# Expert weights in three transfers of 4 MB in place of six of 2 MB

## The chip, the cores and the metric

The kernel runs on one core of one Trainium2 chip. The metric is the device time of one execution, in microseconds (us). A core has engines that run side by side: TensorE (PE; its weight loads are PEld), VectorE (DVE), ScalarE (ACT), GpSimd (POOL) and SyncE (SP), which only issues transfers here. Sixteen DMA engines move data between HBM and the on-chip memory (SBUF), which has 128 partitions. Engines wait for each other, and for transfers, on semaphores.

## The reference

It is one decoder block over 512 tokens of width 1024, in float32. A mixing part comes first: a normalisation, a projection, a causal convolution of 31 taps and a sliding-window attention, both gated and added to the residual stream. A mixture of experts follows, and it is what the change is about:

```python
logits = (t @ w_router + b_router).astype(F32)
top_val, top_idx = lax.top_k(logits, TOP_K)          # 4 of 32 experts for each token
gate = jax.nn.softmax(top_val, axis=-1)
...
h = xb @ w_mlp1[e] + b_mlp1[e]                       # rows of expert e; w_mlp1[e] is 1024 x 2048
glu, lin = jnp.split(h, 2, axis=-1)
glu = jnp.minimum(glu, SWIGLU_LIMIT)
lin = jnp.clip(lin, -SWIGLU_LIMIT, SWIGLU_LIMIT)
a = glu * jax.nn.sigmoid(SWIGLU_ALPHA * glu) * (lin + 1)
return a @ w_mlp2[e] + b_mlp2[e]                     # w_mlp2[e] is 1024 x 1024
```

The experts' outputs, weighted by the gate, are added for each token; a last normalisation ends the block.

## The kernel before

Up to about 500 us the mixing part runs, with its own weights in chunks of 512 KB (rows of 4 KB per partition). Then the experts are gone through one after the other, in a loop that every engine runs for itself (`moe_sync`, `moe_tensor`, `moe_vector`, `moe_scalar`, `moe_gpsimd`); the engines meet at semaphores. How many rows an expert has decides whether two or three groups of 32 rows are worked on (`work(i, NG - 1)` or `work(i, NG)`): a narrow expert has up to 64 rows, a wide one up to 96. An order made on the chip has experts 0 wide, 1 and 2 narrow, then wide and narrow in turn from 3 to 28, then 29 to 31 narrow.

**Weights.** An expert's weights are 12 MB: 8 MB of `w1` (eight blocks k of 128 input channels, 8 KB per partition each) and 4 MB of `w2`. There is room for one expert: `t.w1` is 64 KB and `t.w2` 32 KB per partition. SyncE (loop at L1002 to L1009) refills it piece by piece with the next expert's weights: four transfers of `w1`, two blocks k each (L1006), and two of `w2` (L1009). Each is 2 MB, 16 KB on end in HBM for each partition. Each waits until TensorE has used the same piece for the expert at work (`s_w1used`, `s_w2used`), and all stand in one queue, in order. The first expert's weights are loaded earlier (L227, L229, and L996 for the last piece of `w1`).

**TensorE** (`work`): the first product (`up`, L1136) for k = 0 to 3 over all groups, with a wait for a piece of `w1` ahead of every second k (L1178) and a count of `s_w1used` behind it; between them a small dispatch product (L1111) for a later expert, and then a bias product (L1120). Then, group by group, k = 4 to 7; only the last group counts these pieces as used. Ahead of the last group of a wide expert, or after both groups of a narrow one, `turn_act(i, 0)` transposes the first group's activation (L1148), for which VectorE must be done with it. Then `turn` (L1129) transposes the next expert's rows, and `down` makes the second product (L1162) for each group; the first group waits for each half of `w2`, and the last counts each half as used.

**VectorE** finds a later expert's rows and slots, waits for the landing of the last expert's scatter (`dve.wait_ge(t.s_scat, i * 16)`, then L1393, which writes the next scatter's indices), and only then does bias, clamp and product of the expert at work, group by group (L1293 to L1302). ScalarE makes the sigmoid in between (L1082) and scales the second product's output into `ysb` (L1094).

**GpSimd** issues two indirect transfers per expert, in its own DMA queue (q0; SyncE's is q1): a gather of a later expert's rows of `u2` (L1029, an index for each of 128 partitions, 4 KB a row), once TensorE has transposed the rows that stood in the buffer; and the scatter of this expert's rows to `y_rows` (L1053, 96 rows of 4 KB). Indices out of bounds are skipped.

After the last expert's turn three loads of `y_rows` (L1016, rows of 4 KB, issued from 1482 us on while the last weights are still in the queue), four smaller ones (L1021), sums, the normalisation and the output close the kernel.

Of the kernel before, what the change touches and what calls it, by code (L numbers as in the profile page):

```python
# [30 lines left out]
P = 128  # L31
# [19 lines left out]
NG = CAP // G  # L51
K_EACH = 4
PAIRS = KB // 2
FC = 256
LIMIT = 7.0
ALPHA = 1.702
# [134 lines left out]
def program(nc, t, moe):  # L191
# [5 lines left out]
    with nc.Block() as block:  # L197

        @block.sync
        def _(sp):  # L200
            for q in range(4):
                sp.dma_start(t.xT[:, 2 * q:2 * q + 2, :], t.d_xT[:, 2 * q:2 * q + 2, :]).then_inc(t.s_xT[q], 16)

            for s in range(NSLOT):
                sp.dma_start(t.wring[:, s, :], t.d_dense[s]).then_inc(t.s_w[s], 16)
                if s == 1:
                    sp.dma_start(t.kf[:, :], t.d_kf).then_inc(t.s_kf, 16)
            with sp.Fori(1, C_KV // NSLOT) as r:
                for s in range(NSLOT):
                    sp.wait_ge(t.s_prod, (r - 1) * NSLOT + s + 1)  # L210
                    sp.dma_start(t.wring[:, s, :], t.d_dense[bass.ds(r * NSLOT + s, 1)].rearrange("a p n -> (a p) n")).then_inc(t.s_w[s], 16)
            for n in range(C_KV, C_GATE + NSLOT):
                if n not in SKIP:
                    if n - NSLOT not in SKIP:
                        sp.wait_ge(t.s_prod, used(n - NSLOT))
                    sp.dma_start(t.wring[:, n % NSLOT, :], t.d_dense[n]).then_inc(t.s_w[n % NSLOT], 16)
            with sp.Fori(C_GATE // NSLOT + 1, N_CHUNK // NSLOT) as r:
                for s in range(NSLOT):
                    sp.wait_ge(t.s_prod, (r - 1) * NSLOT + s - 1)
                    sp.dma_start(t.wring[:, s, :], t.d_dense[bass.ds(r * NSLOT + s, 1)].rearrange("a p n -> (a p) n")).then_inc(t.s_w[s], 16)  # L220

            sp.wait_ge(t.s_prod, used(C_WOUT - 1))
            sp.dma_start(t.h[:, :, :], t.d_x.rearrange("(a p) d -> p a d", p=P)).then_inc(t.s_x, 16)

            sp.wait_ge(t.s_merge, 2 * KB)
            for q in range(PAIRS - 1):
                sp.dma_start(t.w1[:, 2 * q:2 * q + 2, :], t.d_w1[0, q]).then_inc(t.s_w1[q], 16)  # L227
            for q in range(2):
                sp.dma_start(t.w2[:, 2 * q:2 * q + 2, :, :], t.d_w2[0, q]).then_inc(t.s_w2[q], 16)  # L229

            for j in range(TT):
                sp.wait_ge(t.s_u2, j + 1)
                sp.dma_start(t.d_u2[j * P:(j + 1) * P, :], t.u2[:, j, :]).then_inc(t.s_u2out, 16)
            moe["sync"](sp)
# [743 lines left out]
def mixture(nc, t):  # L978
# [14 lines left out]

    def moe_sync(sp):
        sp.wait_ge(t.s_u2out, 16 * TT)
        sp.dma_start(t.w1[:, KB - 2:KB, :], t.d_w1[0, PAIRS - 1]).then_inc(t.s_w1[PAIRS - 1], 16)  # L996
        sp.wait_ge(t.s_lists, 1)
        n = piece_count(sp)
        last = sp.value_load(t.lists[0:1, P + 1:P + 2], min_val=E - 1, max_val=E + MORE - 1)

        sp.dma_start(t.gfin[:, :], t.d_gfin.partition_broadcast(P)).then_inc(t.s_fin, 16)
        with sp.Fori(1, n) as i:  # L1002
            e = expert_of(sp, i)
            for q in range(PAIRS):
                sp.wait_ge(t.s_w1used, i * PAIRS + (q + 1 - PAIRS))
                sp.dma_start(t.w1[:, 2 * q:2 * q + 2, :], t.d_w1[bass.ds(e, 1), q].rearrange("e p a n -> (e p) a n")).then_inc(t.s_w1[q], 16)  # L1006
            for q in range(2):
                sp.wait_ge(t.s_w2used, i * 2 + (q - 1))
                sp.dma_start(t.w2[:, 2 * q:2 * q + 2, :, :],  # L1009
                             t.d_w2[bass.ds(e, 1), q].rearrange("e p j a n -> (e p) j a n")).then_inc(t.s_w2[q], 16)  # L1010

        sp.wait_ge(t.s_scat, last * 16)
        for r in range(TOPK - 1):
            if r:
                sp.wait_ge(t.s_w1used, last * PAIRS + r)
            sp.dma_start(t.early[r], t.d_y4[:, :, r, :]).then_inc(t.s_early[r], 16)  # L1016

        sp.wait_ge(t.s_sum, TT)
        sp.wait_ge(t.s_scat, n * 16)
        for j in range(TT):  # L1020
            sp.dma_start(t.u2[:, j, :], t.d_y4[:, j, TOPK - 1, :]).then_inc(t.s_hin[j], 16)  # L1021
        for j in range(TT):
            sp.wait_ge(t.s_res, j + 1)
            sp.dma_start(t.out[j * P:(j + 1) * P, :], t.u2[:, j, :]).then_inc(t.s_out, 16)
        sp.wait_ge(t.s_out, 16 * TT)
# [79 lines left out]
    def moe_tensor(pe):  # L1105
# [45 lines left out]
        def down(i, g, last):  # L1151

            pe.wait_ge(t.s_ae, i * NG + g + 2)
            pe.wait_ge(t.s_ysb, i * NG + (2 if g == 2 else 1))
            if g == 0:
                pe.wait_ge(t.s_b1, i * 2 + 2)
            for b in range(4):
                if g == 0 and b % 2 == 0:
                    pe.wait_ge(t.s_w2[b // 2], i * 16 + 16)
                for x in range(2):  # L1160
                    for c in range(4):
                        mm = pe.matmul(bank[PY[g % 2]][c * G:(c + 1) * G, 0:FC], t.aT[:, g, x, b * G:(b + 1) * G], t.w2[:, b, x, c * FC:(c + 1) * FC],  # L1162
                                       start=(b == 0 and x == 0), stop=(b == 3 and x == 1), tile_position=(0, c * G))
                if g == last and b % 2:
                    mm.then_inc(t.s_w2used, 1)
                if b == 2 and g < last:
                    turn_act(i, g + 1)
                    if g + 2 == NG - 1 and last < NG - 1:
                        after(t.s_at)
            if g < last:  # L1170
                mm.then_inc(t.s_y, 1)

        def work(i, groups):

            last = groups - 1
            for k in range(K_EACH):
                if k % 2 == 0:
                    pe.wait_ge(t.s_w1[k // 2], i * 16 + 16)  # L1178
                for g in range(groups):
                    mm = up(k, g)  # L1180
                if k % 2:
# [6 lines left out]
            for g in range(groups):  # L1188
# [2 lines left out]
                    turn_act(i, 0)  # L1191
                for k in range(K_EACH, KB):
                    if g == 0 and k % 2 == 0:
                        pe.wait_ge(t.s_w1[k // 2], i * 16 + 16)
                    mm = up(k, g)
                    if g == last and k % 2:
                        mm.then_inc(t.s_w1used, 1)
# [233 lines left out]
def build(nc, io):  # L1431
    with ExitStack() as ctx:
# [31 lines left out]
        def sems(name, n):  # L1464
            return [sem(f"{name}_{i}") for i in range(n)]
# [207 lines left out]
        t.s_xT = sems("s_xT", 4)  # L1673
        t.s_w = sems("s_w", NSLOT)
        t.s_w1 = sems("s_w1", PAIRS)
        t.s_w2 = sems("s_w2", 2)
        t.s_early = sems("s_early", TOPK - 1)
        t.s_hin = sems("s_hin", TT)

# [37 lines left out]
def lay_out(a):  # L1717
# [6 lines left out]
    def by_channel(v):  # L1724
# [18 lines left out]
        "d_wr": a["w_router"][0].reshape(KB, P, E).transpose(1, 0, 2).reshape(P, KB * E),  # L1743
        "d_br": a["b_router"][0], "d_gfin": a["g_final"],
        "d_b2": np.tile(a["b_mlp2"][0], (TT, 1)), "d_b1": b1,
        "d_w1": a["w_mlp1"][0].reshape(E, PAIRS, 2, P, 2 * D).transpose(0, 1, 3, 2, 4),
        "d_w2": a["w_mlp2"][0].reshape(E, 2, 2, 2, P, D).transpose(0, 1, 4, 2, 3, 5),
    }


# [11 lines left out]
```

## Time and profile before

| | before |
|---|---|
| time, median of 3 runs | 1530.13 us (1528.08 to 1532.41) |
| span of the profiled execution | 1526.3 us |
| TensorE busy | 1392.7 us, 91% |
| VectorE, ScalarE, GpSimd busy | 712.6, 597.6, 332.3 us |
| queue 1 (SyncE), of 16 DMA engines | 455.19 MB, 72.5% of the span |
| queue 0 (GpSimd) | 16.79 MB, 2.9% |
| transfers of expert weights | 192 of 2048 KB, median 21.0 us from issue to landing |
| mean granted TensorE clock | 0.980 |

The span goes from the first to the last instruction of one profiled execution; what lies around it is 3.8 us against the median of the runs. DMA shares are means over the core's 16 DMA engines. In a chain of waits each piece begins where what released it ends; a piece "DMA" goes from issue to landing, and so holds the time in the queue. The granted clock is 1 at TensorE's full 2.4 GHz and 0.5 at 1.2 GHz.

### The profile page before, as it was taken

To read this page: it belongs to the slowest core of one execution; us is meant where nothing else is said; L and a number is where in the kernel's file an instruction comes from. 1 tells how busy PE (TensorE), PEld (TensorE's weight loads), DVE (VectorE), ACT (ScalarE), POOL (GpSimd) and SP (SyncE) were. 2 spreads that over 40 slices of the span, in tenths; PEclk is the share of its full clock that TensorE was granted. 3 is DMA by queue.
4 is the path that set the end of the run, shared out by engine and by line. 5 is a ranking of instruction groups with operands and counts; after the bars stand their busy time and mean duration, and the time that the engine had idled before them with its cause. 6 is when DMAs were issued, how large, how long until landed. Compare 5 with 4: busy or idle time off the path is not lost.

```text
span 1526.3 us, 34263 instructions
## 1 busy us (share of the span) xinstructions
PE 1392.7 (91%) x12957; PEld 743.5 (49%) x12958; DVE 712.6 (47%) x1761; ACT 597.6 (39%) x1198; POOL 332.3 (22%) x222
## 2 busy tenths in 40 slices
PE   6999899899999889999999999999999999999882
PEld 4888776566777343344334333343333433434331
DVE  7999978887225532233233322332233322333237
ACT  4544445754226133334233333333333433334323
POOL 2778786411651000000000000000000000000000
PEclk9999999999999999999999999999999999999996
DMA  4322221111339699999999999999999999999996
GB/s 173 97 96 82 97 83 65 47 43 42 103 108 383 228 389 429 424 429 426 427 429 429 425 424 419 429 417 418 426 411 429 416 416 426 410 428 411 427 408 251
DMA packets 51522, 473.95 MB, mean 311 GB/s; under 512 B 9249, under 2 KB 9633, under 8 KB 26913
## 3 DMA queue, kind: packets, MB, share of 16 engines
q1 hardware_dynamic: 41856, 455.19, 72.5%
q0 software_dynamic: 8480, 16.79, 2.9%
q10 hardware_dynamic: 1152, 1.54, 0.3%
q8 instruction: 20, 0.33, 0.1%
q14 instruction: 14, 0.11, 0.0%
HBM read 470.34 MB, written 16.78 MB: 319 GB/s over the span
## 4 chain that ended last, share of the span: by engine, by line
PE 55%; DMA 25%; DVE 9%; issue 5%; POOL 3%; ACT 3%; DVEq 1%; SPq 0%; POOLq 0%; ACTq 0%
PE bank L1136 24%; DMA big<-in_d_w 23%; PE bank L1162 12%; PE bank L533 12%; DMA y_rows<-mix,sidx 2%; POOL ring_r L247 2%; DVE bank L803 1%; PE bank L1148 1%; PE bank L1129 1%; PE bank L642 1%; PE bank L655 1%; DVE negm L849 1%; PE bank L1120 1%; POOL big L259 1%; DVE sm L846 1%
## 5 line engine op out<-in xcount | busy, mean ns | idle before, releaser
L1136 PE MATMUL bank<-big,ring 128*32 128x512 f32 x4992 | 567.2, 600 | 47.8 <-DMA big<-in_d_w 28.9
L1136 PEld LDWEIGHTS bank<-big,ring 128*32 128x32 f32 x4992 | 151.7, 110 | 379.3 <-issue 331.6
L1162 PE MATMUL bank<-big,mix 128*32 128x256 f32 x4992 | 290.5, 382 | 12.1 <-DMA big<-in_d_w 12.0
L1162 PEld LDWEIGHTS bank<-big,mix 128*32 128x32 f32 x4992 | 163.7, 110 | 109.7 <-DMA big<-in_d_w 18.7
L1094 ACT ACTIVATE mix<-bank,sgate 32x256 f32<-32x256 f32 x384 | 178.4, 465 | 66.5 <-PE bank L1162 42.8
L1082 ACT ACTIVATE ring<-ring 128x256 f32<-128x256 f32 x96 | 40.0, 416 | 312.3 <-DVE ring L1295 312.3
L1029 POOL DMA_INDIRECT ring<-u_rows,gidx x34 | 34.4, 1011 | 559.3 <-PE bank L1129 545.7
L1079 ACT ACT_TABLE_LOAD x32 | 41.1, 1283 | 235.4 <-PE bank L1120 235.4
L533 PE MATMUL bank<-mix_r,sm_r 128*128 128x512 f32 x304 | 121.6, 400 | 7.5 <-POOL ring_r L247 7.5
L533 PE MATMUL bank<-mix_r,ring_r 128*128 128x512 f32 x320 | 124.6, 389 | 0.0
L533 PE MATMUL bank<-uT_r,sm_r 128*128 128x512 f32 x304 | 118.4, 390 | 0.0
L803 DVE SCALAR_TENSOR_TENSOR bank<-big,chan,bank 128x512 f32<-128x512 f32 x176 | 116.6, 749 | 0.0
L1053 POOL DMA_INDIRECT y_rows<-mix,sidx x32 | 30.0, 937 | 388.0 <-ACT mix L1094 388.0
L247 POOL TENSOR_TENSOR ring_r<-ring,sm_r 128x1024 fp32r<-128x1024 f32 x40 | 98.3, 2459 | 57.3 <-ACT sm_r L323 56.7
L1263 DVE COPY rowf<-bank 96x7 f32<-96x7 f32 x34 | 5.5, 160 | 200.4 <-PE bank L1111 200.4
L1306 DVE COPY mix<-bank 128x256 f32<-128x256 f32 x96 | 40.7, 424 | 122.1 <-PE bank L1148 122.1
L1293 DVE TENSOR_TENSOR ring<-bank,b 128x512 f32<-128x512 f32 x96 | 65.7, 685 | 44.1 <-PE bank L1136 43.3
L1277 DVE CAST lT_r<-kf 128x128 fp32r (+1 forms) x33 | 7.5, 227 | 158.3 <-PE bank L1120 145.5
L533 PEld LDWEIGHTS bank<-mix_r,sm_r 128*128 128x128 f32 x304 | 57.2, 188 | 22.3 <-issue 5.6
L533 PEld LDWEIGHTS bank<-mix_r,ring_r 128*128 128x128 f32 x320 | 60.1, 188 | 13.8 <-issue 1.7
L533 PEld LDWEIGHTS bank<-uT_r,sm_r 128*128 128x128 f32 x304 | 57.1, 188 | 12.1
L274 POOL TENSOR_TENSOR odd<-odd,angles 128x512 f32<-128x512 f32 x40 | 51.8, 1294 | 15.4 <-ACT angles L365 13.1
(304 smaller groups left out, 1723.9 us busy)
## 6 DMA issues: line engine op xcount, KB each, us to landing
big<-in_d_w SPq DMA_DIRECT2D x192, 2048.0 KB, 21.0
ring<-in_d_dense SPq DMA_DIRECT2D x66, 512.0 KB, 3.3
big<-y_rows SPq DMA_DIRECT2D x2, 2048.0 KB, 21.5
xT<-in_d_xT SPq DMA_DIRECT2D x4, 512.0 KB, 5.9
uT<-in_d_x SPq DMA_DIRECT2D x1, 2048.0 KB, 8.4
u_rows<-xT SPq DMA_DIRECT2D x4, 512.0 KB, 3.6
xT<-y_rows SPq DMA_DIRECT2D x1, 2048.0 KB, 14.8
xT<-y_rows SPq DMA_DIRECT2D x4, 512.0 KB, 5.4
```

Of the source, the lines that this page charges most:

```text
L247: pool.tensor_tensor(t.wlo[:, slot, :], t.wring[:, slot, :], hi.bitcast(F32), ALU.subtract).then_inc(t.s_wlo, 1)
L274: pool.tensor_tensor(t.odd[:, :], t.odd[:, :], t.xcos[:, x % 2, :], ALU.add).then_inc(t.s_third, 1)
L533: mm = pe.matmul(out, a, b, start=start and i == 0, stop=stop and i == 2)
L803: conv.add(dve.scalar_tensor_tensor(row if k == TAPS_V - 1 else acc, tap(k), weight(k), acc, ALU.mult, ALU.add))
L1029: pool.indirect_dma_start(out=t.xg[:, :], out_offset=None, in_=t.d_u2, in_offset=bass.IndirectOffsetOnAxis(ap=t.gidx[:, 0:1], axis=0), bou ...
L1079: act.activation(t.b1[:, half * FC:(half + 1) * FC], bank[PY[half]][:, FC:], ACT.Copy).then_inc(t.s_b1, 1)
L1082: act.activation(t.sig[:, g, :], t.hb[:, g, 0:FC], ACT.Sigmoid, scale=ALPHA).then_inc(t.s_sig, 1)
L1094: out = act.activation(t.ysb[slot, c * FC:(c + 1) * FC], bank[PY[g % 2]][c * G:(c + 1) * G, 0:FC], ACT.Copy, scale=t.sgate[slot, bass.ds(i ...
L1136: mm = pe.matmul(halves(bank[g][c * G:(c + 1) * G, :], FC), t.xe[:, k, PLACE[g]:PLACE[g] + G], cols, start=(k == 0), stop=(k == KB - 1), t ...
L1162: mm = pe.matmul(bank[PY[g % 2]][c * G:(c + 1) * G, 0:FC], t.aT[:, g, x, b * G:(b + 1) * G], t.w2[:, b, x, c * FC:(c + 1) * FC], start=(b ...
L1293: dve.tensor_tensor(t.hb[:, g, :], bank[g][:, :], t.b1[:, :], ALU.add).then_inc(t.s_hfree, 1)
L1306: dve.tensor_copy(t.aT[:, g, :, :], halves(bank[PT[g]][:, 0:2 * P], P)).then_inc(t.s_ae, 1)
```

## The change

Each expert's weights are laid out in HBM in three pieces in place of six: two halves of `w1` (four blocks k each) and `w2` whole, each 4 MB with 32 KB on end for each partition. SyncE's loop has three waits and three transfers per expert; each waits until TensorE has used all of that piece for the expert at work. TensorE waits for a half of `w1` ahead of its first block and for `w2` ahead of its first block; the semaphores of the second and fourth pair (`ALONE`) now count the first expert alone, whose `w1` still comes in four transfers of 2 MB, cut out of the longer rows, and its `w2` in one of 4 MB.

```diff
--- before.py
+++ after.py
@@ -51,6 +51,8 @@
 NG = CAP // G
 K_EACH = 4
 PAIRS = KB // 2
+
+ALONE = (1, 3)
 FC = 256
 LIMIT = 7.0
 ALPHA = 1.702
@@ -224,9 +226,8 @@
 
             sp.wait_ge(t.s_merge, 2 * KB)
             for q in range(PAIRS - 1):
-                sp.dma_start(t.w1[:, 2 * q:2 * q + 2, :], t.d_w1[0, q]).then_inc(t.s_w1[q], 16)
-            for q in range(2):
-                sp.dma_start(t.w2[:, 2 * q:2 * q + 2, :, :], t.d_w2[0, q]).then_inc(t.s_w2[q], 16)
+                sp.dma_start(t.w1[:, 2 * q:2 * q + 2, :], t.d_w1[0, q // 2, :, 2 * (q % 2):2 * (q % 2) + 2, :]).then_inc(t.s_w1[q], 16)
+            sp.dma_start(t.w2[:, :, :, :], t.d_w2[0]).then_inc(t.s_w2, 16)
 
             for j in range(TT):
                 sp.wait_ge(t.s_u2, j + 1)
@@ -993,7 +994,7 @@
 
     def moe_sync(sp):
         sp.wait_ge(t.s_u2out, 16 * TT)
-        sp.dma_start(t.w1[:, KB - 2:KB, :], t.d_w1[0, PAIRS - 1]).then_inc(t.s_w1[PAIRS - 1], 16)
+        sp.dma_start(t.w1[:, KB - 2:KB, :], t.d_w1[0, 1, :, 2:4, :]).then_inc(t.s_w1[PAIRS - 1], 16)
         sp.wait_ge(t.s_lists, 1)
         n = piece_count(sp)
         last = sp.value_load(t.lists[0:1, P + 1:P + 2], min_val=E - 1, max_val=E + MORE - 1)
@@ -1001,13 +1002,11 @@
         sp.dma_start(t.gfin[:, :], t.d_gfin.partition_broadcast(P)).then_inc(t.s_fin, 16)
         with sp.Fori(1, n) as i:
             e = expert_of(sp, i)
-            for q in range(PAIRS):
-                sp.wait_ge(t.s_w1used, i * PAIRS + (q + 1 - PAIRS))
-                sp.dma_start(t.w1[:, 2 * q:2 * q + 2, :], t.d_w1[bass.ds(e, 1), q].rearrange("e p a n -> (e p) a n")).then_inc(t.s_w1[q], 16)
-            for q in range(2):
-                sp.wait_ge(t.s_w2used, i * 2 + (q - 1))
-                sp.dma_start(t.w2[:, 2 * q:2 * q + 2, :, :],
-                             t.d_w2[bass.ds(e, 1), q].rearrange("e p j a n -> (e p) j a n")).then_inc(t.s_w2[q], 16)
+            for half in range(2):
+                sp.wait_ge(t.s_w1used, i * PAIRS + 2 * half + 2 - PAIRS)
+                sp.dma_start(t.w1[:, 4 * half:4 * half + 4, :], t.d_w1[bass.ds(e, 1), half].rearrange("e p a n -> (e p) a n")).then_inc(t.s_w1[2 * half], 16)
+            sp.wait_ge(t.s_w2used, i * 2)
+            sp.dma_start(t.w2[:, :, :, :], t.d_w2[bass.ds(e, 1)].rearrange("e p j a n -> (e p) j a n")).then_inc(t.s_w2, 16)
 
         sp.wait_ge(t.s_scat, last * 16)
         for r in range(TOPK - 1):
@@ -1155,8 +1154,8 @@
             if g == 0:
                 pe.wait_ge(t.s_b1, i * 2 + 2)
             for b in range(4):
-                if g == 0 and b % 2 == 0:
-                    pe.wait_ge(t.s_w2[b // 2], i * 16 + 16)
+                if g == 0 and b == 0:
+                    pe.wait_ge(t.s_w2, i * 16 + 16)
                 for x in range(2):
                     for c in range(4):
                         mm = pe.matmul(bank[PY[g % 2]][c * G:(c + 1) * G, 0:FC], t.aT[:, g, x, b * G:(b + 1) * G], t.w2[:, b, x, c * FC:(c + 1) * FC],
@@ -1175,7 +1174,7 @@
             last = groups - 1
             for k in range(K_EACH):
                 if k % 2 == 0:
-                    pe.wait_ge(t.s_w1[k // 2], i * 16 + 16)
+                    pe.wait_ge(t.s_w1[k // 2], 16 if k // 2 in ALONE else i * 16 + 16)
                 for g in range(groups):
                     mm = up(k, g)
                 if k % 2:
@@ -1191,7 +1190,7 @@
                     turn_act(i, 0)
                 for k in range(K_EACH, KB):
                     if g == 0 and k % 2 == 0:
-                        pe.wait_ge(t.s_w1[k // 2], i * 16 + 16)
+                        pe.wait_ge(t.s_w1[k // 2], 16 if k // 2 in ALONE else i * 16 + 16)
                     mm = up(k, g)
                     if g == last and k % 2:
                         mm.then_inc(t.s_w1used, 1)
@@ -1673,7 +1672,7 @@
         t.s_xT = sems("s_xT", 4)
         t.s_w = sems("s_w", NSLOT)
         t.s_w1 = sems("s_w1", PAIRS)
-        t.s_w2 = sems("s_w2", 2)
+        t.s_w2 = sem("s_w2")
         t.s_early = sems("s_early", TOPK - 1)
         t.s_hin = sems("s_hin", TT)
 
@@ -1743,8 +1742,8 @@
         "d_wr": a["w_router"][0].reshape(KB, P, E).transpose(1, 0, 2).reshape(P, KB * E),
         "d_br": a["b_router"][0], "d_gfin": a["g_final"],
         "d_b2": np.tile(a["b_mlp2"][0], (TT, 1)), "d_b1": b1,
-        "d_w1": a["w_mlp1"][0].reshape(E, PAIRS, 2, P, 2 * D).transpose(0, 1, 3, 2, 4),
-        "d_w2": a["w_mlp2"][0].reshape(E, 2, 2, 2, P, D).transpose(0, 1, 4, 2, 3, 5),
+        "d_w1": a["w_mlp1"][0].reshape(E, 2, 4, P, 2 * D).transpose(0, 1, 3, 2, 4),
+        "d_w2": a["w_mlp2"][0].reshape(E, 4, 2, P, D).transpose(0, 3, 1, 2, 4),
     }
 
 
```

## Rows read from the trace of the kernel before

**Rows 1.** By stretch: length, engines' busy us (instructions), clock, DMA share, GB/s

```profile
512.00:530.00 18.00, 17.90 (x162) 5.58 (x154) 6.20 (x22) 4.06 (x6) 0.00 (x0) 1.00 0.70 246
...
600.00:720.00 120.00, 117.78 (x1387) 49.53 (x1385) 39.33 (x125) 43.84 (x93) 7.73 (x8) 1.00 1.01 427
720.00:1400.00 680.00, 644.17 (x7470) 265.31 (x7474) 212.64 (x671) 238.28 (x501) 42.49 (x44) 1.00 1.00 422
1400.00:1482.00 82.00, 67.53 (x754) 28.34 (x746) 24.19 (x80) 30.89 (x63) 4.80 (x5) 0.96 1.00 426
```

**Rows 2.** Issue to landing of transfers of w1 (L1006), 720 to 1400 us

```profile
DMA to landing us min/median/max: 17.3/21.8/25.4
```

**Rows 3.** TensorE's waits, 720 to 1400 us: total, times, longest

```profile
PE bank L1136 <- DMA big<-in_d_w: 15.3, 10, 1.6
PE bank L1162 <- DMA big<-in_d_w: 12.0, 11, 1.5
```

**Rows 4.** Chain of waits, two starts of narrow experts: start, length (us), what

```profile
1067.35 3.64 PE bank L1136 x32
...
1130.01 3.64 PE bank L1136 x32
```

**Rows 5.** Chain of waits, experts 2 to 5

```profile
590.97 4.41 PE bank L1162 x48
...
600.52 5.36 PE bank L1136 x48
...
638.40 10.47 DMA y_rows<-mix,sidx
...
651.50 0.44 PE bank L1148 x2
...
652.59 2.73 PE bank L1162 x48
...
660.41 5.36 PE bank L1136 x48
...
679.00 0.37 PE bank L1148 x2
...
695.86 3.64 PE bank L1136 x32
```

**Rows 6.** Timeline of SyncE, the first loads of expert 1: start, length

```profile
512.87 17.88 SPq L1006 DMA_DIRECT2D big<-in_d_w  x4
```

**Rows 7.** DMA queues: packets, MB, share; 800 to 1380 us, then 1498 to 1506

```profile
q1 hardware_dynamic: 16106, 234.54, 95.9%
q0 software_dynamic: 4752, 9.79, 4.3%
...
q1 hardware_dynamic: 295, 1.14, 35.3%
```

**Rows 8.** Landings: gather at 507, 1491, 800-1380; scatter, 800-1380; w1 at 512.87

```profile
DMA to landing us min/median/max: 3.7/3.7/3.7
...
DMA to landing us min/median/max: 6.8/6.8/6.8
...
DMA to landing us min/median/max: 10.0/10.4/10.7
...
DMA to landing us min/median/max: 9.4/9.6/9.9
...
DMA to landing us min/median/max: 8.0/8.0/8.0
```

**Rows 9.** Timeline of GpSimd, a narrow expert's scatter: start, length, idle before

```profile
665.21 0.93 POOL L1053 DMA_INDIRECT y_rows<-mix,sidx  x1 [10.76 <-ACT mix L1094]
```

**Rows 10.** Timeline of TensorE: start, length, instructions, idle before and its end

```profile
589.87 0.44 PE L1148 MATMUL bank<-kf,mix 128*128 128x128 f32 x2 [1.86 <-DVE mix L1302]
...
1406.14 3.64 PE L1136 MATMUL bank<-big,ring 128*32 128x512 f32 x32 [0.38 <-issue]
...
1420.93 6.87 PE L1136 MATMUL bank<-big,ring 128*32 128x512 f32 x48 [3.87 <-DMA big<-in_d_w]
```

## The prediction

> **What bounds the kernel now.** I read the page first: TensorE is 91% busy and the DMA engines stand at nine tenths or more from 570 us on, so both could be the bound. The table of busy time by stretch decides [rows 1]: from 600 us to 1482 us the DMA share is 1.00 and 422 to 427 GB/s move, and here lie the experts. Next, the weight transfers: those of w1 land 17.3 to 25.4 us after their issue [rows 2]. Moving 2 MB (2.10e6 bytes) at 427 GB/s takes 4.9 us, so three or four transfers stand in line when one is issued: SyncE's waits for TensorE cost nothing yet, and issues some ten microseconds later would starve nothing. Yet TensorE waits only 27.3 us for weights from 720 to 1400 us [rows 3]: it is only a little faster than the DMA engines.
>
> So there are two clocks. The experts from 3 to 28 alternate wide (96 rows, W) and narrow (64 rows, N), 13 pairs. In the DMA-bound stretch a pair, from one N to the next, takes 1130.01 - 1067.35 = 62.7 us [rows 4]. Where weights are not yet late, the chain of waits shows TensorE's own pace [rows 5]: W is 695.86 - 660.41 = 35.45, N is 660.41 - 600.52 - 35.45 = 24.4 (both Ws are alike), 59.9 together. Beside weights the chain has one more piece, the scatter of an expert's rows: in N, 10.47 us from 638.40, then VectorE, then TensorE's transposes at 651.50 and the second product at 652.59. VectorE waits for that landing before it touches the next expert. The scatter is already as long as N's first product.
>
> **The change part by part.** *Instructions.* SyncE has three waits and three issues per expert in place of six; nobody waits for SyncE itself, as transfers stand in line: 0. TensorE keeps its waits (two of them now on a constant): 0. The first expert has the same 16 KB rows for w1, and w2 as one transfer that lands when its second half did: 0.
>
> *Slots.* Half 0 of w1 goes free after four k, not two: 5.4 us later in W, 3.6 in N [rows 4, 5]. Half 1 and w2 wait for 16 and 32 more of 48 matmuls that take 5.36 and 2.73 us [rows 5]: 1.8 us each. With 12 us and more still in line then, 0. TensorE now waits for 4 MB to land whole. As long as the DMA engines are the bound this moves its idle time about, up to one 4.9 us transfer at each of three places, but the pair still takes what the DMA engines take. At the two ends it shows: the second expert's first transfer is issued some 5.7 us after 512.87 [rows 6], but the stream stands idle in that stretch anyway (share 0.70 from 512 to 530 [rows 1]): between 0 and 5.7, I take 2. The last w2 is used whole, up to 1.8 us later.
>
> *The rows themselves.* From 800 to 1380 us queue 1 took 95.9% of 16 x 580 us for 234.54 MB, 14,315 rows of 16 KB, so 0.622 us a row [rows 7]. 4 KB rows took 35.3% of 16 x 8 us for 278 rows, 0.1625 each. Four of them are 0.65: joining saves about 0.01 us a time. A 32 KB row is then 1.235 us (1.244 if nothing is saved). Each engine has 8 rows of each transfer, so a pair is 96 x 0.622 = 59.7 before and 48 x 1.235 = 59.3 after, plus gathers and scatters, 4.3% of 62.7 = 2.7: 62.4 against 62.0. The gain on a DMA-bound pair is 0.4 us, bounds 0 and 1 (joining saves nothing, or twice what the 4 KB rows say).
>
> *What stands beside long rows.* GpSimd's gathers and scatters share the DMA engines. A gather is 128 rows, 8 per engine; a scatter 96, 6 per engine. Alone, a gather lands after 3.7 us; beside 4 KB rows (the last one, at 1491 us, when the loads of y have taken the weights' place in line) after 6.8; beside 16 KB rows after 10.4 [rows 8]. Let one row of the weight queue pass ahead of each of its rows: 8 x 0.1625 = 1.3 leaves 6.8 - 3.7 - 1.3 = 1.8 for something else, and 8 x 0.622 = 5.0 leaves 10.4 - 3.7 - 5.0 = 1.7. The same rest both times: the engines do alternate row by row, whatever the row's length. So with 32 KB rows the gather takes 8 x 0.613 = 4.9 more, 15.3, and the scatter 6 x 0.613 = 3.7 more: 9.6 becomes 13.3. Bounds: 9.6, if a 32 KB row can be interrupted, and about 15.5, if all that the scatter loses beside weights (9.6 less some 3.4 alone, two rows under the gather's) doubles. I take 13.3, as two row lengths follow the rule. The gather has some 30 us until it is used: 0.
>
> The Trainium skill (DMA: Bandwidth & Descriptors, "Queues, rings and completion order") has each DMA engine go round its queues and drain a whole packet of one before the next. The three landing times above agree with it; taken as the rule it gives the same 13.3 us, without it the scatter stays at 9.6.
>
> *What waits for the scatter.* Nothing hides it. In N the scatter of W is issued 638.40 - (600.52 + 35.45) = 2.4 us after N's start [rows 5]. It lands at 2.4 + 13.3 = 15.7; from landing to second product are 652.59 - 648.87 = 3.7, and from there to the next expert 660.41 - 652.59 = 7.8. N becomes 27.2, 2.8 over its 24.4. In W the scatter of N is issued 665.21 - 660.41 = 4.8 after the start [rows 9]; landing at 18.1, TensorE's transpose 651.50 - 648.87 = 2.6 later at 20.7 (today 679.00 - 660.41 = 18.6 [rows 5]), then 695.86 - 679.00 = 16.9: W becomes 37.6. Queued behind VectorE's wait are its adds, then ScalarE's sigmoid, then that transpose. The pair is 27.2 + 37.6 = 64.8, above the 62.0 of the DMA engines: **the chain through the scatter replaces the DMA engines as the bound**. They then stand idle 2.8 us a pair; where that falls on W's scatter, up to two rows per engine pass unhindered, 1.2 us, so a pair is 63.6 to 64.8. I take 64.2.
>
> *Sum.* Expert 2 is narrow and stands on its scatter today (TensorE waits 1.86 us for VectorE [rows 10]): +3.7. The 13 pairs take 13 x 64.2 = 834.6; today 1406.14 - 600.52 = 805.6 [rows 5, 10]: +29.0. The last three experts are N, DMA-bound today (share 1.00 [rows 1]); after, at least 62.0/2 each: 0 to -2, I take -1. Together +31.7 on the span of 1526.3: 1558.0. The median of the runs, 1530.13, lies 3.8 over it, so **1562 us**.
>
> **The rivals.** *Still DMA-bound.* If the chain's pair stays under 62, that is if the scatter takes under some 11.9 us (each us counts twice), the stream stays full and only the ends and the shorter rows count: +2 +1.8, and 31/2 x -0.4 = -6 or 0. That gives 1528 to 1534, say 1531. For it: the two clocks are only 2.1 us a pair apart, and that a 32 KB row stays one piece no row shows, as none is over 16 KB. It includes that the engines cut the row, so that the change does less than it says. Against it: the alternation row by row at both lengths [rows 8]. Chance 0.23.
>
> *Faster.* A transfer costs a fixed time that three fewer would save. Alone, the one at 512.87 lands after 8.0 us [rows 8], 3.1 over its 4.9; were that paid in line, 31 x 3 x 3.1 = 288 us would go, 1242 us. A share of 1.00 [rows 1] leaves no such gaps. What may be saved is the row's own overhead, with the upper bound of 1 us a pair 15 us, less the 4 at the ends: 1519 to 1525. The scatter must stay under 11 us for that. Chance 0.11.
>
> The Trainium skill (DMA: Bandwidth & Descriptors, "Anatomy of one DMA") fits a fixed 2.0 us per DMA to its measurements, and would have the larger transfers faster. By that, an estimate, 31 x 3 x 2.0 = 186 us would go, 1344 us. The trace disagrees for transfers in line, by the share above, so this holds the least part of that chance, 0.01.
>
> *Slower still: the clock.* After an idle 3.87 us TensorE ran 48 matmuls in 6.87 us [rows 10] that take 5.36 at 660.41 [rows 5]; soon after an idle 1.86 us [rows 10], the row at 590.97 has 4.41 for what takes 2.73 at 652.59 [rows 5]. Waits of up to 1.6 us [rows 3] left the granted clock at 1.00 [rows 1]. After the change N's idle time ahead of the transposes is about 3 us and W's 2.1. If one of the two a pair brings half the clock, 13 x 1.6 = 21 us are added: 1583. Chance 0.16, as one idle time of about that size did.
>
> **How the numbers follow.** The forecast, chain through the scatter at full clock, has 0.50; its own range is 1545 (a scatter of 12.6) to 1570. With the clock's rival 0.66 is slower, with 0.23 and 0.11 for the others. Less than 0.3%, 4.6 us, this kernel's measurement can't tell from none. The range goes from the DMA-bound case to the clock's: 1526 to 1583, leaving out the faster case and the far ends.
>
> **What would show it.** Right: scatters land after 12.5 to 14 us, gathers after about 15; rows are 32 KB and half as many, at about 1.23 us; the chain of waits has a scatter in nearly every expert; DMA share falls to about 0.96 in the steady stretch; a pair takes over 63.5 us; TensorE idles ahead of its transposes, on VectorE. Wrong: scatters still at 9.6 us, or a pair of 62 us with share 1.00 and TensorE's idle time ending on weights. A pair under 61.5 us would overturn the reading that the DMA engines set the pace.

## The result and the profile after

The kernel after takes **1568.5 us** (median of 4 runs, 1565.1 to 1570.8), the kernel before, run beside it, 1531.3 us: a ratio of 1.0241, 95% interval 1.022 to 1.0261. That is 37 us slower, where 32 us were forecast; 1562 us were predicted, and the time lies in the range, also in the 1545 to 1570 us of the forecast itself. The profiled execution spans 1569.0 us, 42.7 more than before; it is the longest of the four after (1570.8 us), and that of before the shortest (1528.1), so that 42.7 is more than the 37 us between the medians.

Busy time by stretch, with the columns of [rows 1]:

```profile
600.00:720.00 120.00, 112.24 (x1300) 46.44 (x1296) 34.26 (x111) 40.90 (x86) 6.73 (x7) 0.98 0.95 397
720.00:1400.00 680.00, 633.80 (x7238) 265.24 (x7230) 206.86 (x653) 230.93 (x484) 40.69 (x42) 0.98 0.97 408
1400.00:1482.00 82.00, 72.35 (x852) 32.24 (x848) 27.74 (x86) 29.55 (x65) 4.92 (x5) 0.96 0.98 417
```

From 720 to 1400 us the DMA engines now stand idle 3% of the time and move 408 GB/s in place of 422. They are the bound no more. TensorE's waits in the same stretch, as in [rows 3]:

```profile
PE bank L1147 <- DVE mix L1301: 38.0, 18, 2.8
PE bank L1135 <- issue: 8.2, 21, 0.6
```

The 27.3 us for weights are gone altogether, though each piece is now waited for whole. In their place stand 38.0 us ahead of the transposes (L1147), for VectorE. The transfers of the halves of w1 wait less in line than the small ones of [rows 2], although each has twice as much to move:

```profile
DMA to landing us min/median/max: 12.7/14.9/19.9
```

The DMA queues from 800 to 1380 us, as in [rows 7], with the lines of issues (count, KB each, median us to landing):

```profile
q1 hardware_dynamic: 7759, 225.94, 92.7%
q0 software_dynamic: 4597, 9.57, 4.2%
...
big<-in_d_w SPq DMA_DIRECT2D x54, 4096.0 KB, 14.9
y_rows<-mix,sidx POOLq DMA_INDIRECT x18, 12.7
ring<-u_rows,gidx POOLq DMA_INDIRECT x18, 14.1
```

The 225.94 MB of queue 1 are 6895 rows of 32 KB: 92.7% of 16 x 580 us makes 1.248 us each. A scatter lands after 12.7 us in place of 9.6, a gather after 14.1 in place of 10.4 [rows 8]. The scatters' landings spread more than before:

```profile
DMA to landing us min/median/max: 8.8/12.7/13.1
```

And the chain of waits, as in [rows 5], for experts 4 to 10:

```profile
648.12 12.65 DMA y_rows<-mix,sidx
661.10 0.70 DVE ring L1292
...
663.39 0.44 PE bank L1147 x2
...
664.49 2.73 PE bank L1161 x48
...
677.12 12.88 DMA y_rows<-mix,sidx
...
692.71 0.41 PE bank L1147 x2
693.11 3.57 PE bank L1135 x32
...
712.05 12.62 DMA y_rows<-mix,sidx
...
727.28 0.69 PE bank L1147 x2
...
742.52 11.68 DMA y_rows<-mix,sidx
...
791.50 0.44 PE bank L1147 x2
...
855.97 0.44 PE bank L1147 x2
```

A scatter now stands in it for every expert: landing, VectorE's add 0.3 us later, TensorE's transposes 2.6 us after the landing. From one N's transposes to the next N's, 663.39, 727.28, 791.50, 855.97, are 63.9, 64.2 and 64.5 us. In W the chain comes back to TensorE in the middle of the first product (693.11), in N ahead of the second (664.49).

Where the 42.7 us lie is told by three rows of TensorE's timeline (start, length, instructions, idle time before) with the starts of experts 3 and 29 in [rows 5] and [rows 10]:

```profile
594.95 0.69 PE L1147 MATMUL bank<-kf,mix 128*128 128x128 f32 x2 [5.01 <-DVE mix L1301]
...
606.67 5.36 PE L1135 MATMUL bank<-big,ring 128*32 128x512 f32 x48 [0.19 <-issue]
...
1447.28 3.64 PE L1135 MATMUL bank<-big,ring 128*32 128x512 f32 x32 [0.32 <-issue]
```

Expert 3 starts 606.67 - 600.52 = 6.2 us later. The 13 pairs take 1447.28 - 606.67 = 840.6 us, 35.0 more, 64.7 a pair. From there to the end of the span are 121.7 us in place of 120.2, 1.5 more.

### The profile page after: what moved, and what is told of

Its sections match the earlier page's. It is cut to its first block, busy times and chain, and to the rows that moved or that the text cites. A ratio compares the mean times of both kernels' runs of the same rounds, so it can differ in the third digit from the quotient of the medians.

```text
span 1569.0 us, 33921 instructions
## 1 busy us (share of the span) xinstructions
PE 1406.9 (90%) x12957; PEld 754.4 (48%) x12958; DVE 711.6 (45%) x1761; ACT 598.1 (38%) x1198; POOL 339.5 (22%) x222
## 4 chain that ended last, share of the span: by engine, by line
PE 48%; DMA 22%; DVE 12%; issue 8%; ACT 6%; POOL 3%; DVEq 1%; POOLq 0%; ACTq 0%
DMA y_rows<-mix,sidx 21%; PE bank L1161 19%; PE bank L534 11%; PE bank L1135 10%; ACT mix L1093 4%; PE bank L1147 2%; PE bank L1128 2%; POOL ring_r L248 2%; DVE bank L804 1%; DVE ring L1292 1%; PE bank L643 1%; DVE mix L1297 1%; DVE mix L1301 1%; PE bank L656 1%; DVE negm L850 1%
## 5 line engine op out<-in xcount | busy, mean ns | idle before, releaser
L1161 PE MATMUL bank<-big,mix 128*32 128x256 f32 x4992 | 300.7, 395 | 0.0
L1161 PEld LDWEIGHTS bank<-big,mix 128*32 128x32 f32 x4992 | 169.2, 114 | 103.0 <-issue 21.1
L1093 ACT ACTIVATE mix<-bank,sgate 32x256 f32<-32x256 f32 x384 | 178.7, 465 | 66.5 <-PE bank L1161 42.7
L1052 POOL DMA_INDIRECT y_rows<-mix,sidx x32 | 36.6, 1145 | 386.1 <-ACT mix L1093 386.1
L804 DVE SCALAR_TENSOR_TENSOR bank<-big,chan,bank 128x512 f32<-128x512 f32 x176 | 116.6, 748 | 0.0
L1147 PE MATMUL bank<-kf,mix 128*128 128x128 f32 x156 | 34.9, 306 | 65.4 <-DVE mix L1301 65.4
L1392 DVE CAST sidx<-srow 96x1 int32 x32 | 4.8, 150 | 158.3 <-DMA y_rows<-mix,sidx 158.3
```

The lines of the kernel that those rows point to most:

```text
L804: conv.add(dve.scalar_tensor_tensor(row if k == TAPS_V - 1 else acc, tap(k), weight(k), acc, ALU.mult, ALU.add))
L1052: pool.indirect_dma_start(out=t.d_y, out_offset=bass.IndirectOffsetOnAxis(ap=t.sidx[:, 0:1], axis=0), in_=t.ysb[:, :], in_offset=None, bou ...
L1093: out = act.activation(t.ysb[slot, c * FC:(c + 1) * FC], bank[PY[g % 2]][c * G:(c + 1) * G, 0:FC], ACT.Copy, scale=t.sgate[slot, bass.ds(i ...
L1147: mm = pe.transpose(bank[PT[g]][:, x * P:(x + 1) * P], t.a[:, g, x * P:(x + 1) * P], ident)
```

## The experiments

Each ran beside the kernel before on the same chip; ratios are against that.

**Is it the length of the rows, or the coarser slots?** The kernel after, with each row of 32 KB fetched as two of 16 KB that lie apart in HBM; three transfers of 4 MB, their waits and slots are kept.

```diff
-  sp.dma_start(t.w1[:, 4 * half:4 * half + 4, :], t.d_w1[bass.ds(e, 1), half].rearrange("e p a n -> (e p) a n"))
+  sp.dma_start(two(t.w1[:, 4 * half:4 * half + 4, :].rearrange("p k n -> p (k n)")),
+      t.d_w1[bass.ds(e, 1), 2 * half:2 * half + 2].rearrange("e q p a n -> (e p) q (a n)"))
...
-  "d_w1": a["w_mlp1"][0].reshape(E, 2, 4, P, 2 * D).transpose(0, 1, 3, 2, 4),
+  "d_w1": a["w_mlp1"][0].reshape(E, PAIRS, 2, P, 2 * D).transpose(0, 1, 3, 2, 4),
```

(`w2` likewise; `two` cuts the destination in two.)

> The kernel after with its three transfers of 4 MB, its waits and its slots, but each row of 32 KB is fetched as two rows of 16 KB that lie apart in HBM. Theory A (the row length beside which GpSimd's scatter stands): scatters land after 9.6 us again, the pair of a wide and a narrow expert takes 62.5 us, the DMA share is 1.00, time 1530 to 1538 us. Theory B (coarser slots: TensorE waits for 4 MB to land whole, and a slot goes free only when 4 MB are used): scatters change nothing, time stays at 1563 to 1572 us.

Measured: 1541.5 us, ratio 1.0065 (1.0049 to 1.0082). So 27 of the 37 us go with the rows alone; some 10 us remain with the slots, where theory A's range, up to 1538 us, had left room for 6. Busy time by stretch, TensorE's waits, and the scatters from 800 to 1380 us:

```profile
530.00:566.00 36.00, 29.62 (x336) 11.90 (x332) 7.78 (x26) 9.95 (x22) 1.93 (x2) 0.86 0.79 310
...
720.00:1400.00 680.00, 642.74 (x7468) 270.75 (x7462) 212.66 (x669) 237.15 (x501) 42.35 (x44) 0.99 1.00 418
```

```profile
PE bank L1139 <- DMA big<-in_d_w: 26.2, 11, 2.9
...
PE bank L1151 <- DVE mix L1305: 1.2, 5, 0.4
```

```profile
y_rows<-mix,sidx POOLq DMA_INDIRECT x18, 9.9
```

The DMA share is 1.00 again, TensorE waits for weights and hardly for VectorE, and the scatter is back at 9.9 us. TensorE's dispatch product, which follows the first two k of an expert, marks the experts in every profile: by those of experts 3 and 29 the pair is (1426.0 - 612.2)/13 = 62.6 us. By the same marks it is 64.5 in the kernel after and (1409.7 - 605.8)/13 = 61.8 in the kernel before, so most of what is left of the loss does lie in the pairs: 9.9 us more than before. From the dispatch of expert 0 to that of expert 3 pass 96.0 us in place of 93.1, and from expert 29 to the end 2.0 fewer. In the steady stretch the difference is small, (1366.8 - 738.8)/10 = 62.8 us against (1349.2 - 725.2)/10 = 62.4, by the dispatches of experts 7 and 27. It is the first three pairs that differ most: before, they take 59.5 to 60.4 us, nearly TensorE's own pace, and here 61.2 to 64.1. That fits a stream of weights that starts later, as from 530 to 566 us the share is 0.79 here and 0.94 before:

```profile
530.00:566.00 36.00, 31.37 (x380) 13.85 (x380) 9.14 (x30) 10.97 (x24) 2.21 (x3) 0.95 0.94 377
```

**Is it the wait behind which VectorE stands?** The kernel after with rows of 32 KB, and the wait for the landing moved from ahead of the groups to behind them; the next scatter needs its indices only then.

```diff
-  dve.wait_ge(t.s_scat, i * 16)
-  dve.tensor_copy(t.sidx[:, :], t.srow[:, bass.ds(i, 1)]).then_inc(t.s_sidx, 1)
   for g in range(NG):
       gated(i, g, step, base)
...
       turned(i, g)
+  dve.wait_ge(t.s_scat, i * 16)
+  dve.tensor_copy(t.sidx[:, :], t.srow[:, bass.ds(i, 1)]).then_inc(t.s_sidx, 1)
```

> The kernel after, with VectorE's wait for the landing of the last scatter, and the copy of the scatter's indices behind it, moved from ahead of the expert's groups to behind them. Theory A: scatters still land after 12.7 us or more, but nobody on the path waits for them, so the DMA engines are the bound again: pair 62.0 to 62.7 us, time 1527 to 1536 us. Theory B (coarser slots) : 1563 to 1572 us, since no slot has changed.

Measured: ratio 1.0032 (1.0012 to 1.0052); of its ten executions three, the profiled one among them, took 1528.2 to 1529.7 us and seven 1536.1 to 1539.4, median 1538.1, 2 us over theory A's range. Its stretches, TensorE's waits, and queue 1, gathers and scatters from 800 to 1380 us:

```profile
530.00:566.00 36.00, 30.03 (x356) 12.30 (x352) 8.53 (x30) 11.00 (x23) 1.93 (x2) 0.95 0.85 337
...
720.00:1400.00 680.00, 649.33 (x7515) 271.18 (x7508) 210.81 (x675) 239.45 (x501) 41.65 (x43) 0.99 1.00 422
```

```profile
PE bank L1135 <- DMA big<-in_d_w: 21.8, 11, 2.6
```

```profile
q1 hardware_dynamic: 8086, 235.61, 95.4%
...
ring<-u_rows,gidx POOLq DMA_INDIRECT x19, 15.1
y_rows<-mix,sidx POOLq DMA_INDIRECT x18, 13.9
```

The scatter is slower than ever, 13.9 us, as the weight queue never pauses now, and nobody minds: share 1.00, TensorE waits for weights only, and a pair is (1415.1 - 610.9)/13 = 61.9 us, as before (61.8). In the steady stretch it is (1356.1 - 734.9)/10 = 62.1 us, 0.3 under the kernel before. A row takes 1.231 us here. Undoing the row length or moving the wait, either one, takes away most of the loss: the loss needs both.

The same move in the kernel before:

> The kernel before, with the same move of VectorE's wait. Theory A: the DMA engines are the bound from 600 us on with or without it; only the experts 2 and 4, which stand on a scatter, start their second product some 2 us earlier, and the stream takes that back: 1526 to 1532 us. If the scatter had been a part of the bound before already, some 10 us less than before.

Measured: 1531.9 us, ratio 0.9998 (0.9988 to 1.0008). The scatter was no part of the bound before. And the fourth corner, rows of 16 KB in 4 MB with the wait moved (both edits above):

> Three transfers of 4 MB, each row fetched as two of 16 KB, and VectorE's wait moved behind the groups: the fourth corner of row length against place of the wait. Theory A: beside rows of 16 KB the scatter's 9.6 us already fit, so the move gives nothing: as with the 16 KB rows alone, 1538 to 1543 us. If the place of the wait had a value of its own, about 1536 us or less.

Measured: 1541.0 us, ratio 1.0074 (1.0048 to 1.0099), as without the move.

**Does the scatter go by rows?** The kernel before with each row fetched as two of 8 KB.

```diff
-  sp.dma_start(t.w1[:, 2 * q:2 * q + 2, :], t.d_w1[bass.ds(e, 1), q].rearrange("e p a n -> (e p) a n"))
+  sp.dma_start(t.w1[:, 2 * q:2 * q + 2, :], t.d_w1[bass.ds(e, 1), q].rearrange("e a p n -> (e p) a n"))
...
-  "d_w1": a["w_mlp1"][0].reshape(E, PAIRS, 2, P, 2 * D).transpose(0, 1, 3, 2, 4),
+  "d_w1": a["w_mlp1"][0].reshape(E, PAIRS, 2, P, 2 * D),
```

(`w2` likewise.)

> The kernel before with each row of 16 KB fetched as two rows of 8 KB that lie apart in HBM; transfers, waits and slots as they were. Theory A: a scatter stands beside rows of half the length, so it lands after 9.6 - 6 x 0.31 = 7.7 us and a gather after 7.9 us. The bound stays the DMA engines; a row's own overhead of about 0.01 us, 96 times a pair, makes the pair 63.5 us and the time about 1544 us; without such an overhead 1531 us. If the delay of a scatter goes by bytes in flight and not by rows, it stays at 9.6 us.

Measured: 1545.2 us, ratio 1.0088 (1.0071 to 1.0105), and for queue 1, gathers and scatters from 800 to 1380 us:

```profile
q1 hardware_dynamic: 30016, 231.42, 96.4%
...
ring<-u_rows,gidx POOLq DMA_INDIRECT x18, 8.4
y_rows<-mix,sidx POOLq DMA_INDIRECT x18, 7.7
```

With a full stream beside them, scatters land after 7.7, 9.6 and 13.9 us with rows of 8, 16 and 32 KB. Doubling the rows adds 1.9 and then 4.3 us: six times the row's own time, 0.31 and 0.61, gives 1.9 and 3.7. Gathers land after 8.4, 10.4 and 15.1 us: 2.0 and 4.7 more, where eight times that gives 2.5 and 4.9; 7.9 us were expected beside rows of 8 KB. So the delay is about one row of the stream for each row of the small transfer, within some fifth of it. The row's overhead shows as well: 231.42 MB are 28,250 rows of 8 KB, 0.317 us each, and two of them take 0.012 us more than one of 16 KB, 1.1 us over the 96 of a pair; the kernel is 13 us slower.

Rows that are skipped stand in line too. The 19 gathers and 18 scatters of [rows 7] are 4752 packets, 9 and 7 on each of the 16 engines, one more than the 8 and 6 rows; but 9.79 MB are only 2390 rows of 4 KB, out of 19 x 128 + 18 x 96 = 4160. And the scatters of wide experts, which move more rows, land after 9.75 us on the mean before, those of narrow ones after 9.51.

**What did the slots cost?** Two halves of the coarser slots, each alone in the kernel before. First the late release:

```diff
   for q in range(PAIRS):
-      sp.wait_ge(t.s_w1used, i * PAIRS + (q + 1 - PAIRS))
+      if q % 2 == 0:
+          sp.wait_ge(t.s_w1used, i * PAIRS + (q + 2 - PAIRS))
...
-  for q in range(2):
-      sp.wait_ge(t.s_w2used, i * 2 + (q - 1))
+  sp.wait_ge(t.s_w2used, i * 2)
+  for q in range(2):
```

> The kernel before with its six transfers of 2 MB and rows of 16 KB, but SyncE issues the two transfers of a half of w1 only when all four blocks k of it are used, and both of w2 only when all of it is used. Theory C (what the coarser slots cost is paid once, when the stream of weights starts: at 564 us the kernel before has two transfers of expert 2 in, the one with 16 KB rows in 4 MB transfers none): weights end 8 to 10 us later, time 1538 to 1542 us, pair 62.5 us as before. Theory D (the cost lies in TensorE's wait for 4 MB to land whole): 1530 to 1533 us.

Measured: 1534.2 us, ratio 1.0024 (1.0012 to 1.0037), less than theory C had said and more than theory D. Two of its stretches:

```profile
512.00:530.00 18.00, 18.00 (x162) 5.54 (x158) 4.93 (x19) 3.64 (x5) 0.00 (x0) 0.98 0.45 171
...
720.00:1400.00 680.00, 643.10 (x7483) 265.89 (x7486) 211.19 (x669) 238.73 (x500) 41.51 (x43) 1.00 1.00 420
```

From 720 us on nearly all is as before (a pair of experts 7 to 27 takes 62.6 us, 62.4 before); at the start, from 512 to 530 us, the share is 0.45 in place of 0.70 [rows 1]. SyncE's timeline has the first loads of expert 1, as in [rows 6], 8.2 us later than before:

```profile
521.06 12.42 SPq L1007 DMA_DIRECT2D big<-in_d_w  x4
```

Of these 8.2 us the late release makes 5.7: expert 0 itself ran 2.5 us later in this execution (its dispatch product starts at 515.2 us, before at 512.7). Then the wait for 4 MB whole:

```diff
-  if g == 0 and b % 2 == 0:
-      pe.wait_ge(t.s_w2[b // 2], i * 16 + 16)
+  if g == 0 and b == 0:
+      for q in range(2):
+          pe.wait_ge(t.s_w2[q], i * 16 + 16)
...
-  if k % 2 == 0:
-      pe.wait_ge(t.s_w1[k // 2], i * 16 + 16)
+  if k == 0:
+      for q in range(2):
+          pe.wait_ge(t.s_w1[q], i * 16 + 16)
```

(k = 4 likewise.)

> The kernel before, with its transfers, rows and releases, but TensorE waits for both transfers of a half of w1 and of w2 before it uses the first. Theory C: the DMA engines stay the bound, and only the last w2 shows, 1 to 2 us: 1531 to 1535 us. Theory D: 1537 to 1542 us.

Measured: 1536.0 us, ratio 1.0032 (1.0016 to 1.0048), between the two theories. In its profile 7.8 us lie between the landing of the last w2 and TensorE's last product, 6.0 before; the other 3 us have no place of their own there. By the ratios the halves make 3.7 and 4.9 of the slots' 10 us, each known to some 2 us; by the medians 4.0 and 5.8 of 9.7. That each costs about half is what was measured; theory C, all at the start, and theory D, all in the wait, both fall.

**What does the half clock cost?** The profile after has 10 spells of half clock between 600 and 1440 us (in one of them the transposes at 727.28 take 0.69 us, at 663.39 they take 0.44), that of before has one. Four idle products keep TensorE at work where it waited:

```diff
   if g == NG - 1:
       pe.wait_ge(t.s_slots, i + 4)
+      keep_running(pe, t, 4)
       turn_act(i, 0)
...
       after(t.s_up)
+      keep_running(pe, t, 4)
       turn_act(i, 0)
```

> The kernel after, with four idle products (0.45 us each, 1.8 us together, results unused) on TensorE just ahead of its wait for VectorE, where it stands idle some 2 us. Theory E (the idle time brings spells of half clock on top of the scatter's delay; the profile after has some ten of them between 600 and 1440 us): they go, and with them 10 x 1.7 us: about 1552 us and a pair of 63.3 us. Theory F (the half clock is hidden behind the next scatter anyway): 1563 to 1571 us; where the idle products are longer than the wait, up to 10 us more.

Measured: 1567.0 us, ratio 1.0239 (1.022 to 1.0258), as the kernel after. TensorE's wait for VectorE, and the stretch:

```profile
PE bank L1147 <- DVE mix L1303: 7.3, 11, 0.9
```

```profile
720.00:1400.00 680.00, 664.29 (x7445) 292.73 (x7437) 210.87 (x663) 230.82 (x486) 40.58 (x42) 1.00 0.98 411
```

No spell of half clock is left between 600 and 1440 us, but a pair is still (1443.6 - 612.8)/13 = 63.9 us by the dispatch products, 0.6 under the kernel after. The chain tells why so little is gained. Cut at the issues of the scatters of experts 2 and 28, a pair is two scatters and the rest, from each landing to the next issue. In the kernel after it is 24.5 us of scatters and 40.1 of the rest, here 25.7 and 38.4. So without the half clock the rest is 1.75 us a pair shorter, and the idle products add nothing to it: 38.4 is also what the pair from 648.12 to 712.05 has in the kernel after (63.93 - 12.65 - 12.88). But the scatters take 1.1 us a pair more, on the mean 12.8 us where they took 12.3, as the weight queue pauses less. The 8 us that the 13 pairs gain are not shown in the time: the profiled execution, 1563.6 us, is the shortest of four, and the median is that of the kernel after within 2 us.

**Once more the kernel after, and the one with the wait moved**, one execution each:

> The kernel after once more, to see which of its losses come back. Its first profile ended 5.1 us later behind TensorE's last product than the kernel before, because GpSimd spent 7.83 us on issuing the last scatter in place of 1.24. If that belongs to the change, it is here again; if it falls by chance, some 6 us lie between executions with and without it. The pair of a wide and a narrow expert: 64 to 65 us either way.

> The kernel after with VectorE's wait moved behind the groups, once more. Its ten executions lay in two groups, three at 1528 to 1530 and seven at 1536 to 1539 us; the profiled one was of the first. If this one is of the second, the profile shows where the 9 us lie: at the last scatter's issue (7.8 us in place of 1.2), at the start of the stream, or in the pairs (61.9 us so far).

The kernel after took 1566.1 us, a span of 1564.2, with the same pair, 64.5 us by the dispatch products in both. GpSimd's timeline, the last scatter, first in the first profile after, then in this one (start, length, instruction, idle time before):

```profile
1540.54 7.83 POOL L1052 DMA_INDIRECT y_rows<-mix,sidx  x1 [10.76 <-ACT mix L1093]
```

```profile
1540.31 3.29 POOL L1052 DMA_INDIRECT y_rows<-mix,sidx  x1 [10.76 <-ACT mix L1093]
```

So 4.5 us of the first profile's 42.7 come and go with the execution. Both lie above all five profiles of kernels with transfers of 2 MB, where this issue takes 1.02 to 1.24 us; in the eight with 4 MB it takes 1.25 to 7.90. The kernel with the wait moved took 1530.6 us, like the three shorter executions of it above; where the seven longer ones lose some 9 us stays open, as no profile of one was taken.

**A version meant to have both gains.** Wait moved, rows of 32 KB, and the weights of experts 0 to 2 in the six small transfers, so that the stream starts as it did:

```diff
+  for i in (1, 2):
+      e = expert_of(sp, i)
+      for q in range(PAIRS):
+          sp.wait_ge(t.s_w1used, i * PAIRS + (q + 1 - PAIRS))
+          sp.dma_start(t.w1[:, 2 * q:2 * q + 2, :], t.d_w1[bass.ds(e, 1), q // 2, :, 2 * (q % 2):2 * (q % 2) + 2, :].rearrange("e p a n -> (e p) a n")).then_inc(t.s_w1[q], 16)
...
-  with sp.Fori(1, n) as i:
+  with sp.Fori(3, n) as i:
```

(The moved wait and the counts of the semaphores are left out here.)

> The kernel after with VectorE's wait moved behind the groups, and with the weights of experts 0 to 2 in six transfers of 2 MB, each with its own release and wait, so that the stream starts as it did before; from expert 3 on three transfers of 4 MB with rows of 32 KB. Theory A with C: scatters land after 13.9 us and nobody waits; a pair takes 61.9 us, 0.6 less than before, over some 14 pairs: 1523 to 1527 us, 5 to 8 us under the kernel before. If the gain of the long rows is lost elsewhere: 1530 to 1533 us.

Measured: 1529.0 us, ratio 0.9991 (0.9978 to 1.0004): no slower than the kernel before, and not shown to be faster. The pair is (1413.0 - 607.2)/13 = 62.0 us, as forecast, but by the same marks it is 61.8 in the kernel before: the forecast's gain of 0.6 us a pair set a mean of 13 pairs against one of the steady stretch. In that stretch the gain is 0.3 us a pair, (1352.9 - 731.6)/10 = 62.1 against 62.4.

The profiled execution is one of two at 1535.3 us; the other ten took 1526.2 to 1530.8. It had the long issue of the last scatter, 7.90 us, and 33.4 us from TensorE's last product to the end; the three profiles with such an issue have 33.4 to 33.5 us there, that of the kernel with the wait moved (issue 1.25 us) 27.2. The seven longer executions of that kernel may have the same long issue, but no profile shows it.

## Why the prediction was right, and where it missed

**The bound before** was read rightly: with the rows back at 16 KB or the wait moved, the DMA share is 1.00 and a pair takes 62.6 or 61.9 us (61.8 before), and moving the wait in the kernel before changes nothing.

**The row's own time.** Forecast 1.235 us, measured 1.231 with a full stream; the gain of 0.4 us on a DMA-bound pair came out as 62.4 - 62.1 = 0.3 in the steady stretch (62.1 in all three profiles with long rows and the wait moved, 62.4 in the kernel before with and without the move), inside the bounds. The rival that a fixed time per transfer would go has no support: half as many transfers, and no gain of that size in any run. The fixed 2.0 us that the prediction takes from the Trainium skill (DMA: Bandwidth & Descriptors, "Anatomy of one DMA") is a fit to transfers issued by GpSimd, and the weights are issued by SyncE.

**The scatter beside long rows.** Forecast 13.3 us and 15.3 for the gather; with a full stream 13.9 and 15.1, in the kernel after, whose stream pauses, 12.7 and 14.1. Working the row rule out of a gather beside 4 KB rows and one beside 16 KB rows was enough. The Trainium skill's rule (DMA: Bandwidth & Descriptors, "Queues, rings and completion order"), a whole packet of one queue before the next queue's turn, agrees with the landings at 8, 16 and 32 KB above if a packet is one row. The packet of about 9 to 17 descriptors that the same section calls typical does not fit them, if a row is a descriptor: from rows of 16 KB to rows of 32 KB the six rows of a scatter were delayed by 4.3 us more, 0.7 us each, where one row of the stream grew by 0.61.

**The chain through the scatter** became the bound, as forecast: 64.2 us a pair against 64.7 measured from start to start (840.6/13). The 13 pairs cost 35.0 us where 29.0 were forecast. The relief from a pausing stream is in the profile: the scatters that land in W took 11.8 us on the mean, 8.8 at the least, those that land in N 12.7.

That the pair came so near is in part luck. Forecast were two scatters of 13.3 us less 0.6 of relief, 26.0, and 38.2 of the rest at full clock. Measured are 24.5 and 40.1: the scatters were 1.5 us shorter, and the rest was 1.9 longer, of which the run with idle products gives 1.75 to the half clock. The 38.2 themselves hold where the clock stays full (38.4).

**Expert 2** cost more: its transposes waited 5.01 us for VectorE in place of 1.86 [rows 10], 3.2 us of the 3.7 forecast; but expert 3 starts 6.2 us late. Some 2 us of it came earlier, in expert 1, whose first product started 1.1 us later and ran 0.9 us longer. The step on the slots had named 2 us at the start, but the sum left them out. The last 1.1 us came behind the transposes, from which to expert 3 pass 11.7 us in place of 10.7.

**The slots** are the term that was mis-sized. "With 12 us and more still in line then, 0" nearly held in the steady stretch: 62.6 us a pair of experts 7 to 27 with the late release alone, 62.7 with the whole landing alone, 62.4 before. But the two ends were set at 2 + 1.8 = 3.8 us, and alone the slots cost 10 (1.0065). The step took the stream's idle time at the start as one that swallows most of the delay. The late release alone cost 4.0 us, most of the 5.7 by which the first transfer came later, so the idle time is for the most part added, not shared. What the wait for 4 MB whole costs beyond the end, some 3 us, was not placed. In the sum the miss hardly showed, since the stream was not the bound there; the DMA-bound rival, priced at 1531 us, should have been at some 1538, the median with the wait moved.

**The clock** was forecast as a rival of 21 us, and what it names came: ten spells. In the rest of the chain they cost 13 x 1.75 = 23 us, about as priced. But the scatters beside it were shorter, so that the pairs lost 13 x 0.6 = 8 us on balance, and in the time nothing clear of noise was shown. The forecast named full clock as its condition, and its time came without it.

**The tail.** From expert 29 to the end 1.5 us were lost where 1 was to be gained; the first profile's long issue of the last scatter, 6.6 us over the one before, is more than the whole difference. In the other execution of the kernel after, by the dispatch products, 113.8 us pass there in place of 116.6. And of the 3.8 us that the sum added for what lies around the span, each execution has 1.8 (1528.08 less 1526.3, 1570.82 less 1569.0); the rest is the distance of the profiled execution from the median.

## What to carry to other kernels

A larger transfer with longer rows makes every small transfer of another queue wait longer, here by about one row for each row of its own, skipped rows included; before lengthening rows, count who waits for the small ones. The fix may be cheaper elsewhere: here moving one wait behind the work that doesn't need it gave back 30 of 37 us. And coarser slots can cost where the stream starts, even if hardly anything shows of it in the steady stretch: the late release alone cost 4 us. Last, compare means over the same experts: a mean over all pairs holds the first ones, which ran at another pace.

## What was not expected of the hardware

GpSimd's issue of the same last scatter took 1.02 to 1.24 us in the five profiles of kernels with weight transfers of 2 MB, and 1.25, 3.29, 3.29, 3.35, 3.36, 7.83, 7.84 and 7.90 in the eight with 4 MB; the scatters in the loop took 0.93 each. What sets it was not found. And TensorE at half clock in ten places cost little on balance, because the scatter that it waits for next was shorter when the weight queue had paused: that link is read from the means, 12.3 us with the spells and 12.8 without, and was not tested by itself.
